# Four tokens at a time: the gathers of peer_v by token instead of by slot, summed in column tiles

**Profile.** How to read it: one execution, slowest core, us unless ns; L and a number is a source line. 1 busy time by engine, 2 the same in 40 slices (tenths; PEclk the granted TensorE clock), 3 DMA queues, 4 the chain that set the end, 5 groups by cost and what they waited for, 6 DMA issues and landing times. The chain is left out here.

```text
span 4612.5 us, 41301 instructions
## 1 busy us (share of the span) xinstructions
PE 3304.8 (72%) x11510; PEld 1835.1 (40%) x11510; DVE 2879.6 (62%) x5807; ACT 852.5 (18%) x2007; POOL 2617.6 (57%) x2244
## 2 busy tenths in 40 slices
PE   6945868847397789565787966787888424667776
PEld 2523553325154554352455425444554211222421
DVE  1236355638857639787774687876638887774353
ACT  1123110011242122113221221142112101011110
POOL 0026300037777657687775666767646687666574
PEclk8965978868599899787998988889999756789896
DMA  5524345469899989899998889999979899999995
GB/s 209 175 86 138 115 128 177 162 180 365 326 333 346 345 318 346 329 394 341 369 374 323 306 315 380 365 352 333 361 274 328 282 326 367 385 402 393 329 364 158
DMA packets 557822, 1372.35 MB, mean 298 GB/s; under 512 B 67034, under 2 KB 258787, under 8 KB 556396
## 3 DMA queue, kind: packets, MB, share of 16 engines
q0 software_dynamic: 306176, 1107.44, 65.2%
q1 hardware_dynamic: 232988, 245.48, 16.0%
q10 hardware_dynamic: 18432, 16.79, 1.1%
HBM read 1357.75 MB, written 11.95 MB: 297 GB/s over the span
## 5 line engine op out<-in xcount | busy, mean ns | idle before, releaser
L2460 POOL DMA_INDIRECT arena<-in_peer_u_dram,arena x1056 | 1296.0, 1227 | 855.1 <-POOLq L2455 468.7
L2568 PE MATMUL bank<-arena 128*128 128x512 f32 (+1 forms) x3144 | 1547.2, 639 | 240.9 <-PEq L2565 117.5
L2460 POOL DMA_INDIRECT arena<-in_peer_v_dram,arena x1056 | 1173.2, 1111 | 726.2 <-PE bank L2568 411.4
L2514 DVE CUSTOM_DVE_ANT_0 arena<-arena 128x1024 f32<-128x1024 f32 (+1 forms) x1056 | 1266.8, 1223 | 446.8 <-DMA arena<-in_peer_u_dram,arena 420.0
L2568 PEld LDWEIGHTS bank<-arena 128*128 128x128 f32 (+1 forms) x3144 | 592.4, 197 | 1040.7 <-issue 831.0
L2530 DVE SCALAR_TENSOR_TENSOR arena<-arena 128x1024 f32<-128x1024 f32 x262 | 336.3, 1284 | 249.1 <-DMA arena<-in_peer_v_dram,arena 232.7
L2551 ACT ACTIVATE arena<-arena 128x128 f32<-128x128 f32 (+1 forms) x786 | 289.2, 394 | 1094.6 <-PE bank L2568 755.8
L2187 POOL DMA_INDIRECT arena<-in_cache_sb_k_dram,arena x64 | 84.2, 1316 | 331.1 <-POOLq L2180 304.2
L817 PE MATMUL bank<-arena 128*128 128x256 f32 (+1 forms) x1024 | 239.5, 394 | 15.1 <-PEq L807 15.1
L817 PEld LDWEIGHTS bank<-arena 128*128 128x128 f32 x1024 | 198.9, 197 | 56.8 <-issue 28.0
L644 PE MATMUL bank<-arena 128*9 128x512 f32 x384 | 186.5, 644 | 27.8 <-PEq L642 14.9
(11 more groups left out here) (347 smaller groups left out, 3717.7 us busy)
## 6 DMA issues: line engine op xcount, KB each, us to landing
arena<-in_w_in_dram SPq DMA_DIRECT2D x52, 1024.0 KB, 12.9
arena<-in_w_ada_dram SPq DMA_DIRECT2D x24, 2048.0 KB, 9.7
arena<-in_w_out_dram SPq DMA_DIRECT2D x24, 1024.0 KB, 13.8
arena<-in_peer_wq_dram SPq DMA_DIRECT2D x24, 1024.0 KB, 16.4
arena<-in_peer_u_dram,arena POOLq DMA_INDIRECT x1056, 6.8
arena<-in_peer_v_dram,arena POOLq DMA_INDIRECT x1056, 6.2
arena<-in_cache_sb_k_dram SPq DMA_DIRECT2D x128, 128.0 KB, 3.9
arena<-in_cache_sb_v_dram SPq DMA_DIRECT2D x128, 128.0 KB, 4.9
```

Of the source, the lines that this page charges most:

```text
L2460: pool_.indirect_dma_start(G_[g % GR][0:b.parts, :], None, tables[0 if which == "u" else 1], bass.IndirectOffsetOnAxis(ap=b.index[:, n:n + ...
L2514: vec.tensor_tensor_reduce(row, row, b.h, 1.0, 0.0, ALU.mult, ALU.add, b.AV[0:b.parts, n:n + 1]).then_inc(freed_by_dve, 1)
L2568: last = pe_.matmul(ps[6 + i][0:b.rows, :], DG[owners[g][1] % NDG][0:b.parts, 0:b.rows], G_[g % GR][0:b.parts, i * GBLK:(i + 1) * GBLK], s ...
```

**Old kernel.**

| | us |
|---|---|
| time, median of 3 runs (lowest, highest) | 4604.56 (4598.83, 4614.38) |
| span of the profiled execution | 4612.5 |
| TensorE matmul busy | 3304.8 (72%) |
| VectorE busy | 2879.6 (62%) |
| ScalarE busy | 852.5 (18%) |
| GpSimd busy | 2617.6 (57%) |
| HBM read | 1357.75 MB, 297 GB/s over the span |

**Reference program.**

```python
# idx, gate: (n, 128), from two top-16 selections per head and a softmax
def expert_block(args):
    xk, ik, gk = args
    act = jax.nn.gelu(jnp.einsum('nd,ned->ne', xk, u_tab[ik]), approximate=False)
    return jnp.einsum('ne,ned->nd', gk * act, v_tab[ik])      # D = 1024, f32
```

**Patch.** For peer_v a prompt gather now brings the 128 slots of one token, partition = slot. The chosen indices are therefore transposed on TensorE (one transpose and one copy for each tile), and so are the weights. A row of weights per token is the column of a 128x32 matrix that is zero elsewhere, and TensorE multiplies it with the token's rows into the 32 output partitions that the token belongs to. Tokens r, 32+r, 64+r and 96+r make a group; their matmuls follow one another and write to the four quarters of the PSUM bank. VectorE adds no rows any more, and the 128x128 diagonals are gone for the prompt. The 8 sample rows keep the old way. The ring has 12 buffers as before.

```diff
@@ choose(...)
+            if to_pe is not None:
+                vec.sem_inc(to_pe, 1)
             vec.tensor_copy(index[0:r], IDX[0:r])
@@ choice stage, dve
                         if t == after and not u.sample:
+                            vec.wait_ge(pe2dve, 1).then_inc(pe2dve, -1)
+                            vec.tensor_copy(u.IDT[i], ps[2][:, 0:P]).then_inc(dve_own, 1)
+                            vec.wait_ge(dve_own, 1).then_inc(dve_own, -1)
                             vec.sem_inc(chosen, 1)
@@ choice stage, pe
+                        if t == CHOOSE_YIELDS and not u.sample:
+                            pe_.wait_ge(dve2pe, 1).then_inc(dve2pe, -1)
+                            pe_.transpose(ps[2][:, 0:P], PICKS.IDX, ident).then_inc(pe2dve, 1)
@@ experts(...)
+            token = lambda n: n % 4 * QUAD + n // 4
@@ pool
+                    if which == "u" or b.sample:
+                        rows_of = b.index[:, n:n + 1]
+                    else:
+                        rows_of = b.by_token[:, token(n):token(n) + 1]
                     pool_.indirect_dma_start(G_[g % GR][0:b.parts, :], None, tables[0 if which == "u" else 1],
-                                             bass.IndirectOffsetOnAxis(ap=b.index[:, n:n + 1], axis=0)).then_inc(gathered[g % GR], 16)
+                                             bass.IndirectOffsetOnAxis(ap=rows_of, axis=0)).then_inc(gathered[g % GR], 16)
@@ dve
-                    if which == "v" and n in b.on_dve:
-                        g = b.of_row[n]
-                        vec.wait_ge(gathered[g % GR], landed(g))
...
-                            i_ = vec.scalar_tensor_tensor(ACC, G_[g % GR], b.AV[:, n:n + 1], ACC, ALU.mult, ALU.add)
-                        i_.then_inc(freed_by_dve, 1)
-                        vec.wait_ge(freed_by_dve, owners[g][1])
@@ act
-                            act_.activation(DG[order % NDG][0:b.parts, 0:b.rows], b.mark, ACT.Copy, scale=b.AV[0:b.parts, mine:mine + 1]).then_inc(diag_ready, 1)
+                        if not b.sample and n == 3:
+                            act_.wait_ge(weights_turned, 1).then_inc(weights_turned, -1)
+                            act_.copy(WT, ps[6][:, 0:P]).then_inc(act_own, 1)
...
+                        while not b.sample and n >= 3 and b.diagonals < min(QUAD, n // 4 + 2):
+                            r = b.diagonals
+                            if r >= NDR:
+                                act_.wait_ge(freed_by_pe, owners[b.of_row[4 * (r - NDR) + 3]][1])
+                            entry = DR[:, r % NDR, :, :]
+                            by_quad = WT.rearrange("p (j r) -> p j r", j=4)
+                            act_.copy(entry[:, :, (r - NDR) % QUAD], cst("strict_upper")[:, 0:1].broadcast_to([P, 4]))
+                            act_.copy(entry[:, :, r], by_quad[:, :, r]).then_inc(diag_ready, 1)
+                            b.diagonals += 1
@@ pe
+                    if which == "v" and not b.sample:
+                        if t == 2:
+                            pe_.wait_ge(gated, 1).then_inc(gated, -1)
+                            if b.turn > 0:
+                                pe_.wait_ge(flushed, b.turn)
+                            pe_.transpose(ps[6][:, 0:P], b.AV, ident).then_inc(weights_turned, 1)
+                        turned = [r for r in range(QUAD) if min(4 * r + 3 + LAG, b.n - 1) == t]
+                        for r in turned:
+                            pe_.wait_ge(diag_ready, 1).then_inc(diag_ready, -1)
+                            for j in range(4):
+                                g = b.of_row[4 * r + j]
+                                pe_.wait_ge(gathered[g % GR], landed(g))
+                            for i in range(2):
+                                for j in range(4):
+                                    last = pe_.matmul(ps[6 + i][j * QUAD:(j + 1) * QUAD, :], DR[:, r % NDR, j, :],
+                                                      G_[b.of_row[4 * r + j] % GR][:, i * GBLK:(i + 1) * GBLK], start=(r == 0), stop=(r == QUAD - 1))
+                                    if i == 1:
+                                        last.then_inc(freed_by_pe, 1)
```

More of the change, by code:

```diff
@@ L151, with __init__ @@
 class Batch:
-    def __init__(self, layer, n, parts, h, index, gate, mark, rows, x, sample):
+    def __init__(self, layer, n, parts, h, index, by_token, gate, mark, rows, x, sample):
         self.l, self.n, self.parts, self.h, self.index, self.gate, self.mark = layer, n, parts, h, index, gate, mark
+        self.by_token = by_token
         self.rows, self.x, self.sample = rows, x, sample
@@ L160 @@
 NDG = 8
+NDR = 4
 LEAD = 4
 LAG = 2
-ON_DVE = 4
+QUAD = P // 4
 W_IN = 3592
-ON_DVE_ALONE = 2
-FIRST_ON_DVE = 8
 FLUSH_AFTER = 3
-def on_dve(b, n):
-    return not b.sample and n >= FIRST_ON_DVE and n % b.every == b.every - 1
 def build(nc, ins, outs):
@@ L201, in build @@
         gated = sem("gated")
+        weights_turned = sem("weights_turned")
         diag_ready = sem("diag_ready")
@@ L237, in build @@
         PICKS, PICKS_S = Picks(PH), Picks(1)
+        IDT = [AR.room(P).bitcast(I32) for _ in range(3)]
         H2 = [AR.room(D) for _ in range(2)]
@@ L241, in build @@
         AV = [AR.room(SLOTS) for _ in range(2)]
-        DG = [AR.room(P) for _ in range(NDG)]
+        DR = AR.room(NDR, 4, QUAD)
+        DG = [DR.rearrange("p e j c -> p (e j c)")[:, e * NB:(e + 1) * NB] for e in range(NDG)]
+        WT = AR.room(P)
         ACC = AR.room(D)
@@ L296, in modulation_rows, with choose @@
             return MODD[l][NB, lo:hi].partition_broadcast(P)
-        def choose(l, r, lists, T, sc, index, gt, to_act, from_act):
+        def choose(l, r, lists, T, sc, index, gt, to_act, from_act, to_pe=None):
             TV, TI, TF, BV, BI, AF, BF, AI, IDX, SSP = T.TV, T.TI, T.TF, T.BV, T.BI, T.AF, T.BF, T.AI, T.IDX, T.SS
@@ L1799, in dve @@
                     else:
-                        steps = choose(u.l, P, PH, PICKS, SC[i], IDI[u.sets + i], GT[u.sets + i], dve2act, act2dve)
+                        steps = choose(u.l, P, PH, PICKS, SC[i], IDI[u.sets + i], GT[u.sets + i], dve2act, act2dve, dve2pe)
                     for t in range(ticks):
@@ L2420, in experts @@
             batches = [b for phase in phases for which, b, _ in phase if which == "v"]
[L2421 to L2424, removed]
             number = Walked.batches
@@ L2433, in experts @@
                 b.AV = AV[b.turn % 2]
+            for k, b in enumerate(batches):
+                b.previous = batches[k - 1] if k > 0 else None
+                b.clears = not b.sample and k > 0 and b.previous.sample
             for step, (which, b, n) in enumerate(walked):
                 (b.of_dot if which == "u" else b.of_row)[n] = at + step
-                if which == "u" or on_dve(b, n):
+                if which == "u":
                     Walked.by_dve += 1
@@ L2444, in experts @@
                     b.flush_at = step + FLUSH_AFTER
-            for b in batches:
-                b.on_pe = [n for n in range(b.n) if not on_dve(b, n)]
-                b.on_dve = [n for n in range(b.n) if on_dve(b, n)]
             landed = lambda g: 16 * (g // GR + 1)
@@ L2489, in flush @@
                         c = slice(i * GBLK, (i + 1) * GBLK)
[L2490 to L2493, removed]
+                        last = vec.tensor_tensor(ACC[0:r, c], ps[6 + i][0:r, :], (ACC if b.sample else GP)[0:r, c], ALU.mult)
                     last.then_inc(dve_own, 1)
@@ L2496, in flush @@
                     vec.sem_inc(flushed, 1)
-                    if b.on_dve:
-                        vec.tensor_tensor(ACC, ACC, GP, ALU.mult).then_inc(dve_own, 1)
-                        vec.wait_ge(dve_own, 1).then_inc(dve_own, -1)
                     vec.tensor_tensor(b.x, b.x, ACC[0:r, :], ALU.add).then_inc(dve_own, 1)
@@ L2522, in dve @@
                         vec.wait_ge(dve_own, 1).then_inc(dve_own, -1)
+                        if not b.sample and b.clears:
+                            vec.wait_ge(freed_by_pe, b.previous.last_by_pe)
+                            vec.memset(DR, 0.0).then_inc(dve_own, 1)
+                            vec.wait_ge(dve_own, 1).then_inc(dve_own, -1)
                         vec.sem_inc(gated, 1)
-                    if which == "v" and n in b.on_dve:
-                        g = b.of_row[n]
-                        vec.wait_ge(gathered[g % GR], landed(g))
-                        if n == b.on_dve[0]:
-                            i_ = vec.tensor_scalar(ACC, G_[g % GR], b.AV[:, n:n + 1], None, ALU.mult)
-                        else:
-                            i_ = vec.scalar_tensor_tensor(ACC, G_[g % GR], b.AV[:, n:n + 1], ACC, ALU.mult, ALU.add)
-                        i_.then_inc(freed_by_dve, 1)
-                        vec.wait_ge(freed_by_dve, owners[g][1])
                     yield
@@ L2542, in act @@
                             act_.activation(w, w, ACT.Gelu).then_inc(gelu_done, 1)
+                        if b.sample and n == 1:
```

(34 more changed lines are left out.)

**Forecast.** From 1650 us the loop of gathers and their consumers was taken to bind, neither transfers nor consumers alone. 4604.6 us minus about 65, a quarter of 260 from faster transfers, gave 4540 us; 8 in 10 between 4370 and 4760.

**Outcome.** The kernel now needs 2.5% more time.

The changed kernel took 4726.98 us (median, 4712.84 to 4738.81) against 4607.54 us for the kernel before: ratio 1.0248, 95% interval 1.0221 to 1.0276. It is slower by 2.5%. The profiled execution has a span of 4723.3 us.

What follows compares the result with a forecast made beforehand.

Steps and rivals of the forecast that it cites:

- the netting of gain and brake: Gather loop from 1650 us: of 260 us winnable from faster transfers, a quarter, about 65 us, expected because of the brake.
- the brake: Gather ring: a group of four is consumed ten gathers after its first, leaving GpSimd two ahead at worst; about 1.3 us per group.
- the likeliest case: Whole kernel: column tiles run in parallel (0.65), transfers gain about 65 us, giving 4540 us; 0.52 faster by over 0.3%.
- the quarter: Gather loop: the share, about 65 us, of the 260 us from 375 GB/s that was expected to be won.
- the sentence on the other side: Slower case: the brake, or tiles one after another with 530 us more TensorE work, gives about 4780 us; 0.38 slower.
- Tiles side by side: TensorE's peer_v sums: four column tiles run in parallel, about 570 us with samples, 980 less; chance 0.65.
- The mixers' own matmuls then come earlier and buffers are freed earlier: Expert windows, TensorE 0.77 to 0.81 busy: less row-sum work lets mixer matmuls run sooner and frees ring buffers; no separate size.
- bytes and gathers unchanged: Gather traffic: bytes and gathers stay, with 1056 gathers of peer_v at 512 KB.
- The side of the forecast: Whole kernel: faster by over 0.3% had chance 0.52, within 0.10, slower 0.38.

**Why the prediction was wrong.**

The main cause of the 2.5% is the new hold of the gather ring. The prompt's peer_v rows are now summed in groups of four, two steps after the fourth, so that a group's first buffer is busy over ten of the ring's twelve places where peer_v and peer_u gathers alternate. The four alternating stretches grew from 1712.9 to 1957.7 us, and the four stretches with peer_v alone shrank from 910.7 to 768.4: +244.8 - 142.3, with +8.3 elsewhere, is the 110.8 us between the two profiled spans. With groups summed at their fourth gather instead of two steps later, and nothing else altered but the same lag for the few sample rows, the kernel took 4494.4 us; summed row by row, 4462.3 us; and the old kernel with TensorE's sums put ten places late took 4985.4 us, 8.0% more than it needs otherwise.

**The step that failed** was the netting of gain and brake. The prediction took 375 GB/s in place of 342 over 2950 us as what could be won, 260 us, and then said "I expect a quarter of it, about 65 us, since there is a new brake": the brake, which it had described rightly (a group is consumed ten gathers after its first, so that GpSimd can be only two gathers ahead in a ring of twelve), entered the likeliest case only as a gain cut short, never as a loss with a size of its own. Nothing measured stood behind the quarter. The brake's size stood in the sentence on the other side: 1.3 us in each of some 128 groups, 170 us. The number of groups was right, 4 stretches of 32. The loss was 245 us, 1.9 us a group, and 272 us or 2.1 us a group against the row by row sums. In the period read from the timeline GpSimd stands 8.33 us in 18 us. A sum with -142 (what the peer_v stretches gave) and +245 comes out near the measured +111; the forecast of -65 should have been a difference of two such terms, each taken from its own kind of stretch.

**Why the brake was undersized.** The prediction gave no working for its 1.3 us; what follows is read from the timeline and the waits, and the experiments changed only the hold. The order of steps ties TensorE to the other engines. TensorE cannot pass a mixer's matmul before VectorE has done the mixer's step, and VectorE cannot pass a dot product before the newest peer_u row has landed, 7.4 us after its issue in the median. Where GpSimd may be only two gathers ahead, little of that latency is hidden. The steepness fits: with the first buffer held 6, 8 and 10 places, the changed kernel took 4494, 4550 and 4727 us. So does the place of the loss: the three windows that also hold the prompt's token mixers lost 213 us, and the last one, without them, 31.

**Tiles side by side: right, but often at the lower clock, and of little use.** The forecast was 1.97 / 4 = 0.49 us a gather; it is 0.73 us. The total, with the samples' 83.1 us, fell by 720 us (1547.2 to 826.7) and not by 980. The Trainium skill, TensorEngine Tiling (Array Packing), Key Properties, says that tiles work independently and that different ones can execute their weight loads and matmuls in parallel; this trace agrees. Here are one group (four gathers) in a peer_v stretch and one in an alternating stretch, each with its time, TensorE's busy time and, third from the end, the granted clock:

```profile
1755.94:1757.86 1.92, 1.92 (x16) 0.47 (x16) 0.00 (x0) 0.00 (x0) 1.59 (x2) 1.00 1.02 405
2399.02:2402.66 3.64, 3.64 (x18) 0.66 (x17) 2.83 (x5) 0.59 (x1) 0.00 (x0) 0.50 0.02 5
```

At the full clock four gathers took 1.92 us, 0.48 us each and as forecast. The kernel before took 3.60 us for two gathers, eight matmuls, at that clock:

```profile
1753.91 3.60 PE L2568 MATMUL bank<-arena 128*128 128x512 f32 x8
```

At the lower clock a group took 3.64 us, 0.91 us each. What the forecast lacked is that TensorE, with less to do, was granted the lower clock for much of the time (0.737 in the mean over the span, 0.835 before): its median matmul of the row sums took 1034 ns instead of 592. The row by row kernel, at 1.26 us a gather (1294.9 / 1024) and with 551 us more TensorE work, was the faster one: TensorE's busy time in the sums was not what set the end.

**"The mixers' own matmuls then come earlier and buffers are freed earlier"** held only where peer_v stands alone. There 100 us held 78 gathers instead of 67. In the kernel before both TensorE (90.9 us of 100) and VectorE (90.3 us, rows and the next unit's top-16 search) were nearly full there; after it they were busy 53.0 and 78.0 us. The row by row kernel had TensorE at 97.9 us and VectorE at 75.9 and needed 780 us for these stretches, against the changed one's 768. So TensorE's idle time was not needed for that gain. Whether VectorE's lighter load gave it, or the cheaper row on TensorE (1.26 us there, about 1.8 us at the same clock in the kernel before), was not tried alone.

**What was right:** bytes and gathers unchanged (1372.44 MB against 1372.35), the peer_u stretches and the ends nearly unchanged (+8.3 us together), and no cost from reading rows by token, since the changed kernel fed by slot took 4727.1 us against 4727.0. The side of the forecast, which had 0.52 on faster, and the time, 4540 us, were wrong; 4727 us lay inside the stated range.

**What to carry to other kernels.**

Where a ring of buffers is filled by one engine and emptied by others in a fixed order of steps, count for every consumer how many places pass between the fill and the step that frees it, with what is interleaved between; the ring's size minus the largest such count is how far transfers can run ahead, and it should cover their latency. Batching consumption (four rows at a time here) multiplies that count, and a lag that cost some 15 us with single rows (4 places of 12) cost 233 us with groups (10 of 12, against 6): lower the lag with the batch, or free in smaller pieces. When a change gains in one kind of stretch and brakes another, price the stretches apart; a total busy time, such as TensorE's 720 us here, says nothing on either.

**What the runs showed of the hardware that was not expected.**

Products in different quarters ran side by side even where they were not grouped. Summed row by row with 128x32 tiles, a gather cost 1.26 us (two products of 128x512), against 1.97 us with 128x128 diagonals, though the median matmul was as long, 592 ns in both. The gain lies at the seam of two rows: the last step of one and the first of the next coincide, so that a row takes three steps of about 0.43 us and not four. Weight loads took 110 ns in the median against 190.

The granted clock followed TensorE's work: in the alternating stretch of 2150 to 2400 us it was 0.95 in the kernel before (206.7 us busy of 250), 0.69 in the changed one (127.3) and 0.94 row by row (205.2). A mean between the two levels of 1.2 GHz (0.5) and 2.4 GHz (1.0) means that TensorE switches between them; the two groups above ran at 1.00 and at 0.50. The Trainium skill, TensorE: Matmul & The Clock Gate, What's actually happening, says that the gate follows how busy the engine has recently been, and the three numbers agree. The lower clock by itself did not make the kernel slow: with groups summed at their fourth gather it was 0.77 in this stretch and the kernel was 2.5% faster than before.

With peer_v alone the transfers reached 400 GB/s in the changed kernel, where the kernel before had 346 in the same 100 us. The kernel before came to 401 GB/s elsewhere, so 346 was no ceiling of its transfers.
